# A decoder layer on one core: the modulation product and the sparse projection written as one stage

## What was changed

The two first stages become one, `stage_front`.

- The four early chunks of `w_ada` are made as rows too (`ada`): 8 matmuls of 512 columns each. ACT takes the 9x512 result (`take_part`), and PE turns it into columns with four small matmuls against the identity (`add_parts`); one DVE operation adds the biases.
- `w_ada` comes in halves of 1 MB through 4 buffers, `w_a` in four parts. The constants are issued behind them.
- The products with `w_a` are split in three: ACT rounds `w_a` and each tile (`split_w`, `high`), DVE makes the rests (`rest_w`, `rest`), and PE makes 356, 354 and 354 columns, 8 x 3 matmuls for each of the three. The samples' product with `w_a` is a ninth tile of the same form.
- The loop goes tile by tile, two products ahead. The eight late chunks of `w_ada` stand in it, one for a tile; each row of 512 is biased, stored and its bias loaded singly (`take_row`, `load_bias`).
- `w_b` is loaded at the start of `stage_index_scores`. The samples' product with `w_b`, its rotation and its three stores stand at the start of `stage_dilated`.
- `recycle` stands behind `stage_dilated`.

```diff
--- before.py
+++ after.py
...
+def stage_front(k):
...
+    EARLY, NCH, RING = 4, 12, 4
...
+    widths = ((0, 356), (356, 354), (710, 354))
+
+    def ada_bank(c):
+        return bank(k, c if c < EARLY else 7)
...
+            def load_half(i):
+                if i >= RING:
+                    sp.wait_ge(ada_done, i - RING + 1)
+                half = slice(KD // 2 * (i % 2), KD // 2 * (i % 2 + 1))
+                sp.dma_start(ring[i % RING][:], ins["w_ada"][i // 2][:, half]).then_inc(w_loaded[i % RING], 16)
...
+            for i in range(RING):
+                load_half(i)
+            load_x(0)
+            for i in range(RING, 2 * EARLY):
+                load_half(i)
+            for i in range(4):
+                sp.dma_start(w_a[:, 2 * i:2 * i + 2, :], ins["w_a"][:, 2 * i:2 * i + 2, :]).then_inc(wa_loaded[i], 16)
+            load_x(1)
+            for dst, name in ((k.rope64, "rope64"), (k.rope32, "rope32"), (k.xs_t, "xs_t"),
...
+            load_bias(EARLY)
+            for i in range(2 * EARLY, 2 * EARLY + RING):
+                load_half(i)
+            for t in range(NT):
+                if t + 2 < NT:
+                    sp.wait_ge(h_raw, t + 1)
+                    load_x(t + 2)
+                sp.wait_ge(rotated, t + 1)
+                for name, lo, hi in (("k_p", 512, 640), ("v_p", 640, 768), ("ik_p", 1024, 1056)):
+                    sp.dma_start(outs[name][t], pa[t % 2][:, lo:hi]).then_inc(out_stored[t % 2], 16)
+                c = EARLY + t
+                if c + 2 < NCH:
+                    load_half(2 * (c + 2))
+                    load_half(2 * (c + 2) + 1)
+                sp.wait_ge(row_ready, t + 1)
+                sp.dma_start(k.mod_d[:, t * 512:(t + 1) * 512], row[:]).then_inc(row_stored, 16)
+                if c + 1 < NCH:
+                    load_bias(c + 1)
             sp.wait_ge(ps_rope, 1)
...
+            def ada(c):
+                if c == EARLY:
+                    pe.wait_ge(mod_ready, 1)
+                if c > EARLY:
+                    pe.wait_ge(row_ready, c - EARLY)
+                for half in range(2):
+                    i = 2 * c + half
+                    pe.wait_ge(w_loaded[i % RING], 16 * (i // RING + 1))
+                    for q in range(4):
+                        last = nc.tensor.matmul(ada_bank(c)[0:R, :], ct_silu[:, 4 * half + q, :], ring[i % RING][:, q, :],
+                                                start=half == 0 and q == 0, stop=half == 1 and q == 3)
+                    last.then_inc(ada_done, 1)
+
+            def add_parts(c):
+                pe.wait_ge(part_taken, c + 1)
+                if c < EARLY:
+                    for j in range(4):
+                        f = 4 * c + j
+                        last = nc.tensor.matmul(bank(k, 7)[:, f * R:(f + 1) * R], part[c % 2][:, j * P:(j + 1) * P], k.identf[0:R, 0:R],
+                                                start=True, stop=True)
+                last.then_inc(comb_done, 1)
+
...
+            def product(t):
+                u, n = t % 2, P if t < NT else NS
+                if t < NT:
+                    pe.wait_ge(h_ready, t + 1)
+                    high, rest = h_hi[u], h_lo[u]
                 else:
-                    pe.wait_ge(raw_taken, NT + 2)
-                wt = w_a if wi < 0 else k.w_b[wi]
-                for kk in range(KD):
-                    last = nc.tensor.matmul(bank(k, j % 2)[0:NS, 0:n], hs_t[:, kk, :], wt[:, kk, c:c + n],
-                                            start=kk == 0, stop=kk == KD - 1)
-                last.then_inc(ps_done, 1)
+                    pe.wait_ge(hs_ready, 1)
+                    high, rest = k.hs_hi, k.hs_lo
+                if t >= 2:
+                    pe.wait_ge(raw_taken, t - 1)
+                for b, (c, w) in enumerate(widths):
+                    for kk in range(KD):
+                        if t == 0 and b == 0:
+                            pe.wait_ge(wa_split, kk + 1)
+                        last = matmul_split(nc, bank(k, 3 * u + b)[0:n, 0:w], high[:, kk, :], rest[:, kk, :],
+                                            wa_hi[:, kk, c:c + w], wa_lo[:, kk, c:c + w], kk == 0, kk == KD - 1)
+                last.then_inc(proj_done, 1)
...
+            def transpose_q(t):
+                pe.wait_ge(rotated, t + 1)
+                pe.wait_ge(k_taken, t)
...
+            pe.wait_ge(small_loaded, 48)
+            for c in range(EARLY):
+                ada(c)
+                if c >= 1:
+                    add_parts(c - 1)
+            add_parts(EARLY - 1)
+            product(0)
+            product(1)
+            pe.wait_ge(k.const_sem, 16 * 13)
+            for t in range(NT):
+                transpose_q(t)
+                ada(EARLY + t)
+                transpose_k(t)
+                if t + 2 <= NT:
+                    product(t + 2)
...
+            def split_w(kk):
+                act.wait_ge(wa_loaded[kk // 2], 16)
+                nc.scalar.copy(wa_hi[:, kk, :], w_a[:, kk, :]).then_inc(wa_high, 1)
+
+            def high(t):
+                act.wait_ge(h_raw, t + 1)
+                if t >= 2:
+                    act.wait_ge(proj_done, t - 1)
+                nc.scalar.copy(h_hi[t % 2][:], ht[t % 2][:]).then_inc(h_high, 1)
...
+            for c in range(EARLY):
+                take_part(c)
+            for kk in range(4):
+                split_w(kk)
+            high(0)
+            for kk in range(4, KD):
+                split_w(kk)
+            high(1)
+            take(0)
+            high(2)
+            for t in range(NT):
+                take(t + 1)
+                take_q(t)
+                if t + 3 < NT:
+                    high(t + 3)
...
+            def rest(t):
+                dve.wait_ge(h_high, t + 1)
+                dve.tensor_tensor(h_lo[t % 2][:], ht[t % 2][:], h_hi[t % 2][:].bitcast(F32), ALU.subtract).then_inc(h_ready, 1)
+
+            def rest_w(kk):
+                dve.wait_ge(wa_high, kk + 1)
+                dve.tensor_tensor(wa_lo[:, kk, :], w_a[:, kk, :], wa_hi[:, kk, :].bitcast(F32), ALU.subtract).then_inc(wa_split, 1)
...
+            def take_row(c):
+                dve.wait_ge(ada_done, 2 * c + 2)
+                dve.wait_ge(bias_loaded, 16 * (c - EARLY + 1))
+                if c > EARLY:
+                    dve.wait_ge(row_stored, 16 * (c - EARLY))
+                dve.scalar_tensor_tensor(row[:], bank(k, 7)[0:R, :], 0.0 if (c - EARLY) // 2 == 1 else 1.0, bias_r[:],
+                                         ALU.add, ALU.add).then_inc(row_ready, 1)
+
+            dve.wait_ge(comb_done, EARLY)
+            dve.tensor_tensor(k.mod_f[:], bank(k, 7)[:, 0:2 * KD * R].rearrange("p (f r) -> p f r", r=R),
+                              bias_f[:].unsqueeze(2).broadcast_to([P, 2 * KD, R]), ALU.add).then_inc(mod_ready, 1)
+            dve.wait_ge(mod_ready, 1)
+            modulate(0)
+            for kk in range(4):
+                rest_w(kk)
+            rest(0)
+            modulate(1)
+            for kk in range(4, KD):
+                rest_w(kk)
+            rest(1)
...
+            for t in range(NT):
+                turn(t)
+                if t + 2 < NT:
+                    modulate(t + 2)
+                    rest(t + 2)
+                take_k(t)
+                take_row(EARLY + t)
...
+            for g in range(BG):
+                sp.dma_start(k.w_b[g][:], ins["w_b"][g]).then_inc(wb_loaded, 16)
+            sp.wait_ge(wb_loaded, 16 * BG)
...
+            sp.wait_ge(ps_rope, 1)
+            for g in range(BG):
+                c = CA + g * CB + 256
+                sp.dma_start(outs[f"win{g}_s"][:, (WIN[g] - 1) * 512:], k.proj_s[:, c:c + 512]).then_inc(s_stored, 16)
...
+            for j, (g, c, n) in enumerate(chunks_s):
+                for kk in range(KD):
+                    last = nc.tensor.matmul(bank(k, 2 + j)[0:NS, 0:n], k.hs[:, kk, :], k.w_b[g][:, kk, c:c + n],
+                                            start=kk == 0, stop=kk == KD - 1)
+                last.then_inc(ps_done, 1)
+            pe.wait_ge(ps_taken, len(chunks_s))
...
+            dve.wait_ge(ps_taken, len(chunks_s))
+            for g in range(BG):
+                c = CA + g * CB
+                rope(ch, dve, k.proj_s[:, c:c + 512].rearrange("p (h c) -> p h c", c=HD), tmp1, tmp2, k.rope64s[:], ROT)
+            dve.sem_inc(ps_rope, 1)
...
-    stage_modulation(k)
-    stage_project_sparse(k)
+    stage_front(k)
     stage_index_scores(k)
     stage_dilated(k)
+    recycle(k)
     stage_attend_prompt(k)
     stage_attend_samples(k)
-    recycle(k)
     stage_mix(k)
     stage_out(k)
     stage_route(k)
```

More of the change, by code:

```diff
@@ L182, in place_sparse @@
     k.score_off = [0] + [int(x) for x in np.cumsum([P * (t + 1) for t in range(2, NT)])]
-    loads = sb.off
-    k.xt_a = [sb(f"xt{u}", [P, KD, P]) for u in range(2)]
-    k.ht_a = [sb(f"ht{u}", [P, KD, P]) for u in range(2)]
-    sb.off = loads
+    k.mark_loads = sb.off
     k.scores = sb("scores", [P, k.score_off[-1]])
```

(35 more changed lines are left out.)

332 lines of the change are left out of this document (115 added, 217 removed).

## What the kernel has to compute

```python
mod = jax.nn.silu(c) @ w_ada + b_ada              # 9 rows (8 samples, 1 prompt) x 6144
sh1, sc1, g1, sh2, sc2, g2 = jnp.split(mod[:, None, :], 6, axis=-1)
h = x * (1.0 + sc1) + sh1
aq, ak, av, iq, ik, iw, bq, bk, bv, ga, gb = project_mixer_inputs(h, w_in, pos)
ya, yb, new_state = attend(aq, ak, av, iq, ik, iw, bq, bk, bv)
mixed = (sigmoid(ga) * (ya @ w_up_a) + sigmoid(gb) * (yb @ w_up_b)) @ w_o
```

## Baseline

| what | us |
|---|---|
| median of 3 runs | 2435.53 |
| lowest and highest of them | 2431.41, 2439.37 |
| span of the profiled execution, first to last instruction | 2432.3 |
| PE busy in it | 1941.2 (80%) |
| DVE, ACT, POOL busy | 956.8, 508.5, 199.5 |

### Profiler output for the unedited kernel

The page is one execution under the profiler, slowest core; times in us unless marked ns, Lnnn a source line. Parts: engine busy times, 40 slices in busy tenths (PEclk is TensorE's granted clock), DMA queues, the critical chain, the costliest instruction groups (busy, mean ns, idle before and its releaser), DMA issues. The chain is left out here.

```text
span 2432.3 us, 26116 instructions
## 1 busy us (share of the span) xinstructions
PE 1941.2 (80%) x8987; PEld 1301.5 (54%) x9005; DVE 956.8 (39%) x2200; ACT 508.5 (21%) x1080; POOL 199.5 (8%) x212
## 2 busy tenths in 40 slices
PE   8978878989898897888838299996991699999910
PEld 8234424966676665666636299993441344444400
DVE  0021227128686766556351532223543111111147
ACT  0000015124333433433300101101110112121121
POOL 0000001100000000200010000001332000000032
PEclk9989889569899998888957599998995899999965
DMA  6750000311111112993040301114110746862242
GB/s 227 295 198 25 25 27 19 108 48 57 48 55 52 52 55 79 355 330 109 1 173 18 117 25 47 47 47 174 62 51 2 277 172 228 306 230 89 78 156 88
DMA packets 60457, 276.84 MB, mean 114 GB/s; under 512 B 9798, under 2 KB 31488, under 8 KB 51912
## 3 DMA queue, kind: packets, MB, share of 16 engines
q1 hardware_dynamic: 43842, 170.05, 19.4%
q0 software_dynamic: 11936, 89.16, 10.7%
q10 hardware_dynamic: 4608, 16.78, 1.7%
HBM read 239.72 MB, written 80.17 MB: 132 GB/s over the span
## 5 line engine op out<-in xcount | busy, mean ns | idle before, releaser
L2234 PE MATMUL ps<-w_moe,moe_rows_t 128*128 x512 | 229.7, 602 | 15.0 <-DVE moe_rows_t L2326 12.6
L899 PE MATMUL ps<-w_b,hb 128*128 128x512 f32 x384 | 175.1, 610 | 11.2 <-ACT hb L944 11.2
L122 PE MATMUL ps<-h_high,w_mix_high 128*128 128x258 f32 x512 | 147.7, 289 | 41.5 <-DVE h_t_rest L117 41.5
L1001 DVE TENSOR_SCALAR_CACHE_REDUCE hits<-scores,search_ints 128x384 bf16<-128x384 f32 (+2 forms) x192 | 171.3, 942 | 5.0 <-DVE part L1017 3.2
L2234 PEld LDWEIGHTS ps<-w_moe,moe_rows_t 128*128 128x128 f32 x512 | 97.1, 192 | 135.4 <-issue 135.4
L1839 PE MATMUL ps<-w_o,mix 128*128 128x512 f32 x288 | 132.6, 622 | 19.7 <-DMA w_o<-w_o 19.7
L124 PE MATMUL ps<-h_high,w_mix_rest 128*128 128x258 f32 x512 | 146.5, 286 | 0.0
L123 PE MATMUL ps<-h_t_rest,w_mix_high 128*128 128x258 f32 x512 | 146.1, 285 | 0.0
L404 PE MATMUL ps<-w_a,ht 128*128 128x512 f32 (+1 forms) x384 | 132.0, 509 | 17.6 <-DVE ht L471 17.6
L2250 PE MATMUL ps<-w_moe,moe_hid_t 128*128 x256 | 116.7, 598 | 14.7 <-ACT moe_hid_t L2283 14.7
L899 PEld LDWEIGHTS ps<-w_b,hb 128*128 128x128 f32 x384 | 73.7, 197 | 95.7 <-issue 84.0
(11 more groups left out here) (432 smaller groups left out, 3259.1 us busy)
## 6 DMA issues: line engine op xcount, KB each, us to landing
w_moe<-w_moe SPq DMA_DIRECT2D x16, 3072.0 KB, 11.3
win_s<-win POOLq DMA_DIRECT2D x8, 4094.0 KB, 87.7
w_ada<-w_ada SPq DMA_DIRECT2D x12, 2048.0 KB, 8.0
slot_rows<-moe_y ACTq DMA_DIRECT2D x32, 512.0 KB, 3.2
w_mix<-w_mix SPq DMA_DIRECT2D x10, 1408.0 KB, 6.0
xb<-x_tiles SPq DMA_DIRECT2D x26, 512.0 KB, 3.5
w_b<-w_b SPq DMA_DIRECT2D x3, 3072.0 KB, 17.0
win_s<-win POOLq DMA_DIRECT2D x8, 1022.0 KB, 19.4
```

The costliest lines, as they stand in the source:

```text
L122: nc.tensor.matmul(out, w_high, x_high, start=start, stop=False)
L899: last = nc.tensor.matmul(QK, ht[s % 2][:, kk, :], k.w_b[g][:, kk, 0:512], start=kk == 0, stop=kk == KD - 1)
L1001: ch.do(dve.tensor_scalar(hits[j % 2][:, 0:w], k.scores[:, k.score_off[j]:k.score_off[j] + w], level[:, j:j + 1].bitcast(F32), 0.0, ALU.is ...
L2234: last = nc.tensor.matmul(H, rows_t[u][:, kk, :], w[:, bass.ds(at + kk * 512, 512)], start=kk == 0, stop=kk == KD - 1)
```

## Timing with the edit

The edit saved 3.5% of the run time.

The changed kernel takes **2352.2 us** (median of four runs, 2340.76 to 2357.50); the kernel before took 2433.5 beside it (2426.13 to 2439.37). The ratio is 0.9654, 95% interval 0.9616 to 0.9692: about 81 us less, where the forecast was 103. The profiled execution of the change took 2356.83 us, its span is 2354.7; against the span of 2432.3 before that is 77.6 us less, and the 25.7 us that lack against the forecast of 103.3 are what has to be found.

A forecast was written before the change was run, and what follows sets the result against it. PE's queue was taken to bound the front stages. Next stage 126.2 us earlier, 25.1 given back in `stage_dilated`, 2.2 less for `recycle`: -103.3, span 2329.0, median 2332 us; range 2314 to 2356.

The forecast's parts named there:

- What bounds the kernel: Front stages: PE's queue sets the end, busy 112 of the first 125 us and 141 of 167 in the projection loop.
- D: Rival, front loop: PE stays at the 1.2 GHz level, +148 us, 2480; chance 0.03, of which 0.02 end slower.
- Start to modulation, first two products: Front before the loop: first `w_ada` pass at 8.1, modulation ready at 43.3, product 1 ends at 79.1 us.
- 58.9: First products: time in us when DVE has made the other four rests of `w_a`, behind tile 1's modulation.
- The loop: Seven products, eight chunks and 64 transposes on PE: 139.8 us, at 0.152 us a split pass, ending at 218.9.
- B: Rival, front edges: `w_a` lands late, trickle keeps PE slow, passes cost 160 ns; together +10 us, 2342; chance 0.15.
- A: Rival, loop: SP's chain is longer, DVE's rest comes late, each tile waits 2.5 us more; +20, 2352; chance 0.13.
- These 60 us hide them: `stage_index_scores`: the moved `w_b` loads, 22 us, are hidden between gathers' issue at 357.69 and use at 425.62.
- up to 22: `stage_index_scores`: us that the moved loads of `w_b` would cost without the cover.
- What is given back at `stage_dilated`: The samples' product with `w_b` now opens `stage_dilated`; the loop's second product starts 25.1 us later.
- `recycle`: Semaphore clearing, 92 instead of 131 at 0.056 us each: 2.2 us less, PE idle at either place.
- the way from the last transposes to the next stage: End of front: from PE's last transposes at 218.9 to the start of `stage_index_scores` at 226.1 us.

The follow-up runs named there:

- the run with other widths: Changed kernel with its split products cut at 512, 512 and 40 columns instead of 356, 354 and 354: 2372.0 us, ratio 0.9733.
- the dose of one load: Changed kernel with the third of the three `w_b` loads held until PE made the first product of the third index tile: 2344.1 us, ratio 0.9621.
- alone in the other kernel: Kernel before the change with only `recycle` moved, to between `stage_dilated` and `stage_attend_prompt`: 2435.8 us, ratio 0.9997.

## Review

### Why the prediction was right, and what it missed

**What bounds the kernel: right.** PE's queue alone set the end of the loop, at the fast level; D (PE at the slow level through the loop) is out: a chunk takes 7.03 us, and the windows of the loop have the clock at 1.00, as this one (columns as above):

```profile
140.00:160.00 20.00, 20.00 (x98) 13.88 (x97) 6.64 (x22) 2.83 (x7) 0.42 (x2) 1.00 0.42 141
```

(The Trainium skill, TensorE: Matmul & The Clock Gate, section A second HAM failure mode: psum-queue depth-cycling, has a kernel whose PE swings between its levels where it cycles through PSUM banks with micro-idles between the groups; this loop changes banks nine times a tile, has no idle time between the groups, and stayed at 1.00.) In the run with other widths, with the same changes of bank and no idle time either, the clock did fall in five tiles: the slow level of D can come in such a loop without any idle time.

**Start to modulation, first two products: right within 2 us.** First pass at 7.54 for 8.1, `mod_f` ready at 42.4 for 43.3, first split pass at 50.50 for 51.7, the end of product 1 at 77.33 for 79.1. The trickle into bank 0 and the cold passes were there, 0.30 apart. The rests of `w_a` were done some 1.7 us sooner than 58.9, and that made up for the dearer passes of these two products. The constants cost nothing, as said.

**The loop: the right mechanism, a term too small.** Forecast 139.8, measured 223.0 - 77.3 = 145.7. The step was "355 columns are above it: I take 152", from the reasoning that a floor explains the 119.6 at 258 columns better than an addend. A pass costs 0.162, outside the bounds of 150 to 160 that I had put around it. A product of a prompt tile took 11.78 for 10.94, with its slow first pass in it, and the samples' product, whose passes cost 0.158, 11.54: 6 x 0.84 + 0.6 = 5.6 of the 5.9 us. The run with other widths shows where the bounds failed: both took a column at 1 / 2.4 = 0.417 ns with a fixed addend, and between 258 and 512 columns a split pass grows by 0.442 a column. (The estimate of 110 ns that I had interpolated from the Trainium skill, TensorE: Matmul & The Clock Gate, section Back-to-back issue gap, is off by more: the measured 162 decides.) A pass of 0.16 was a sign of B, and of B's three parts this one came true; the other two didn't: ACT rounded `w_a` from 40.7 on without a wait for a landing, and the trickle through bank 0 was back at the fast level from 54 on. A (SP's chain makes each tile 2.5 us longer) is out, no tile has PE waiting; that the time fell on A's 2352 is chance. The forecast's own range, 2322 to 2342 at 0.60, was missed: the 2352.2 lies in the whole range only because A had stretched it, for a reason that didn't occur.

**"These 60 us hide them": wrong.** This is the step that cost most. I looked at who uses the gathered rows (PE, at 425.62) and took that as the time when they are wanted. But POOL, which issues them, waits for their landing before its next pad, at 368.54 before the change (L575), and PE waits for that pad. In the kernel before, the last byte of the four gathers moved at 367.9, so the cover was not 60 us but 0.6. The prediction gave the right price without the cover, "up to 22": the traces show 17.6 in the first part of the stage, and the dose of one load 7.6 of landing for 7.3 forecast. The last words of its list, "gathers that PE waits for behind `w_b`", had the place but not the path over POOL's pad.

**What is given back at `stage_dilated`: right.** +25.4 for +25.1; samples' product 33.98 for 31.1 + 2.6.

**`recycle`: right.** -2.9 for -2.2, and -3.0 alone in the other kernel.

**What no step had.** The attention stages, with equal code, took 381.9 us before and 386.6 after. In the other executions they took 386.6, 386.8, 387.4, 384.9, 383.5, 381.5, 381.4 and 381.3, at granted clocks from 0.79 (the three longest) to 0.81 (the three shortest, and the 381.9 of before): the values at both ends appear with kernels whose front is the same but for one order of POOL, so 4.7 us of the table is no part of this change that the runs can pin down. The second part of `stage_index_scores` (91.9 to 101.7 us) is the same. That an execution can differ by as much with nothing edited is on record too: the nine of the changed kernel spread over 17 us, at mean clocks of 0.877 (the quickest) to 0.870. Why the clock falls as it does in them stays open; it wasn't tried.

**The sum by its steps.** From the forecast of -103.3: the loop +5.9, the first products -1.8 and the way from the last transposes to the next stage (6.5 for 7.2) -0.7; the gathers' queue +17.6 and the second part of that stage +2.6; `stage_dilated` and `recycle` together -0.8 (30.4 - 8.3 = 22.1 for 22.9); attention +4.7, and the end -1.9. That is -77.7, for the 77.6 of the two spans. Two thirds of what lacks are the one step on the gathers. With the gathers behind the pads the kernel takes 2332.7, the 2332 that was forecast; that is in part luck: the loop is still 6 us dearer there, and its profiled execution (span 2327.2) was quick in the parts with equal code (93.6 and 381.3).

### What to carry to other kernels

A DMA that is moved competes with every transfer that is issued behind it on the same engines; its cover is not the time until its bytes are used, but until the first instruction that waits for any of the others, and that may be the issuing engine itself, in a wait that stands there for another reason. Small packets lose most: here each gather packet of 4 or 8 KB took its turn with one of 24 KB. So for a moved load, read the waits of each engine's queue behind the transfers it will stand ahead of. And where a load must stand there, look for an order in which small gathers don't sit ahead of work that others wait for: here one added line, which puts POOL's pads ahead of its gathers, brought 20 us.

A price that is interpolated between two widths wants two widths measured: with one, an addend, a floor and a slope can't be told apart.

### What I had not expected of the hardware

A split pass with 128 columns of weights costs 0.112 us at 40 columns, 0.1196 at 258, 0.162 at 355 and 0.232 at 512: 0.442 ns a column and 5.6 ns, above a floor of 0.112. Float32 passes with 128 columns of weights cost 0.216 at 256 columns, 0.298 at 355 and 0.43 at 512: 0.417 ns for each of the two cycles of a column, and 2 to 3 ns. With weights of only 8 columns (the samples) a split pass takes 0.232 at 512, 0.158 at 354 and 0.026 at 40, so the floor is the weights'.

Gathers issued by POOL 5 us behind 9.4 MB of plain loads land when those have landed: the medians from issue to landing were 15.9 and 20.6 us, before 4.4 and 6.1. The engines are shared one packet for one (316 beside 318 in 20 us), which gives the gathers, with packets of 4 and 8 KB beside 24 KB, 1.69 of 8.45 MB. The delay is 7.6 us for 3.1 MB.

PE can be busy with weight loads and short passes for 98 us, with 2.6 us of idle time in all, and be granted 0.57 of its clock, and 0.65 in some stretches of another execution of the same code; nothing in the runs says which it will be. It can also fall to the slow level without any idle time, as behind the passes of 40 columns (a granted clock of 0.91 over 20 us, a chunk of 8.73 us for 7.03).
